# Output projection of both attention layers begun inside the steps of the last three head pairs, in a two-layer decoder trunk

**Trace summary.** One profiled execution on the slowest core, in us unless ns is written; L12 is line 12 of the kernel. 1 busy time (PEld: TensorE's weight loads), 2 busy tenths in 40 slices (PEclk: granted clock), 3 DMA queues, 4 the chain that ended last, 5 costly groups with the idle time before them and its releaser, 6 DMA issues.

```text
span 1610.1 us, 25524 instructions
## 1 busy us (share of the span) xinstructions
PE 1528.9 (95%) x8450; PEld 1304.9 (81%) x8450; DVE 1293.0 (80%) x1703; ACT 1114.3 (69%) x1442; POOL 78.4 (5%) x57
## 2 busy tenths in 40 slices
PE   7899988999987886999999999999999999999996
PEld 6899967999977765888888888888888888888885
DVE  5788765555548865999999999999999998998995
ACT  5555555334445654878878878878878878878874
POOL 1332100000000000000000000000000000000000
PEclk9999988999999998999999999999999999999999
DMA  9844335666612354999999999999999999999991
GB/s 266 212 140 142 105 106 178 187 182 184 171 52 78 119 185 166 392 386 377 395 380 366 391 384 363 392 386 347 408 384 350 403 386 352 401 386 353 397 392 67
DMA packets 226976, 455.34 MB, mean 283 GB/s; under 512 B 12832, under 2 KB 120496, under 8 KB 226928
## 3 DMA queue, kind: packets, MB, share of 16 engines
q1 hardware_dynamic: 222784, 439.52, 75.1%
q0 software_dynamic: 4144, 15.22, 3.8%
HBM read 445.52 MB, written 9.18 MB: 282 GB/s over the span
## 4 chain that ended last, share of the span: by engine, by line
PE 87%; DVE 7%; ACT 3%; DMA 2%; issue 1%; DVEq 0%; ACTq 0%; POOL 0%; POOLq 0%
PE ps L686 27%; PE ps L688 27%; PE ps L687 27%; PE ps L1049 2%; PE ps L765 2%; DVE w_lo L1370 2%; DMA big<-in_even_w_in 1%; ACT w_hi L1085 1%; DVE small L1436 1%; PE ps L780 1%; DVE z L1414 1%; PE ps L795 1%; PE ps L713 1%; DVE z L1433 1%; PE ps L991 0%
## 5 line engine op out<-in xcount | busy, mean ns | idle before, releaser
L1370 DVE TENSOR_TENSOR w_lo<-big,w_hi 128x1024 fp32r<-128x1024 f32 (+1 forms) x843 | 986.5, 1210 | 231.9 <-ACT w_hi L1085 155.5
L1311 ACT CAST w_hi<-big 128x1024 fp32r<-128x1024 f32 x672 | 693.7, 1056 | 137.5 <-PE ps L688 133.6
L686 PE MATMUL ps<-w_hi,m_hi 128*128 128x512 f32 (+1 forms) x1008 | 391.9, 389 | 4.6 <-DVE w_lo L1370 4.6
L687 PE MATMUL ps<-w_lo,m_hi 128*128 128x512 f32 (+1 forms) x1008 | 389.6, 386 | 0.0
L688 PE MATMUL ps<-w_hi,m_lo 128*128 128x512 f32 (+1 forms) x1008 | 389.5, 386 | 0.0
L686 PE MATMUL ps<-h_hi,w_hi 128*128 128x256 f32 (+1 forms) x824 | 239.6, 291 | 5.5 <-DVE w_lo L1370 4.2
L687 PE MATMUL ps<-h_lo,w_hi 128*128 128x256 f32 (+1 forms) x824 | 235.1, 285 | 0.0
L688 PE MATMUL ps<-h_hi,w_lo 128*128 128x256 f32 (+1 forms) x824 | 234.9, 285 | 0.0
L1085 ACT CAST w_hi<-big 128x1024 fp32r<-128x1024 f32 (+1 forms) x171 | 165.2, 980 | 96.2 <-PE ps L688 82.6
L686 PEld LDWEIGHTS ps<-w_hi,m_hi 128*128 128x128 f32 x1008 | 189.8, 188 | 43.6 <-issue 6.2
L688 PEld LDWEIGHTS ps<-w_hi,m_lo 128*128 128x128 f32 x1008 | 189.7, 188 | 38.4
(11 more groups left out here) (225 smaller groups left out, 1231.6 us busy)
## 6 DMA issues: line engine op xcount, KB each, us to landing
big<-in_odd_w_gate SPq DMA_DIRECT2D x112, 1024.0 KB, 7.3
big<-in_odd_w_up SPq DMA_DIRECT2D x112, 1024.0 KB, 7.6
big<-in_odd_w_down SPq DMA_DIRECT2D x112, 1024.0 KB, 7.5
big<-in_even_w_in SPq DMA_DIRECT2D x42, 512.0 KB, 4.0
big<-in_even_w_gate SPq DMA_DIRECT2D x22, 512.0 KB, 3.8
big<-in_even_w_up SPq DMA_DIRECT2D x22, 512.0 KB, 3.8
big<-in_even_w_down SPq DMA_DIRECT2D x22, 512.0 KB, 3.5
big<-in_w_out SPq DMA_DIRECT2D x20, 512.0 KB, 4.1
```

The lines of the kernel that those rows point to most:

```text
L686: mm(dst, a[0], b[0], start=start, stop=False, **kw)
L687: mm(dst, a[0], b[1], start=False, stop=False, **kw)
L1311: nc.scalar.copy(w_hi[:, slot, :], ring[s][:, (u % 2) * UNIT:(u % 2 + 1) * UNIT]).then_inc(s_hi, 1)
L1370: return V.tensor_tensor(dst, src, lead.bitcast(F32), ALU.subtract)
```

**Old kernel.**

| what | value |
|---|---|
| time, median of 3 | 1610.37 us |
| profiled execution: time, span | 1611.96 us, 1610.1 us |
| TensorE matmul busy | 1528.9 us (95%) |
| VectorE, ScalarE busy | 1293.0 us (80%), 1114.3 us (69%) |
| TensorE in the chain of work that ended last | 87% |
| layer 0: projection of pair 8 to the last output unit | about 197 to 250 us |
| layer 1: the same | about 563 to 612 us |

**Task.**

```python
for i in range(DEPTH):
    h = rmsnorm(x, mixer_norm[i])
    if i % 2 == 0:
        parts = split_cols(h @ even_w_in[j], [ATTN_W] * N_DIL + [ATTN_W, ATTN_W, CROSS_WIDTH])
        mix = mixer_dilated(parts[:N_DIL], parts[N_DIL], parts[N_DIL + 1], rel_bias)   # 16 heads, 3 branches
        qc = parts[N_DIL + 2]
    else:
        ...
        mix = mixer_dsa(q, c_kv, q_idx, k_idx, w_idx, odd_w_uk[j], odd_w_uv[j], rel_bias)   # 16 heads
    cross = cross_attention(qc, mem_n, w_mem_kv[i])                                     # 4 heads
    x = x + jnp.concatenate([mix, cross], axis=-1) @ w_out[i]
    h = rmsnorm(x, ffn_norm[i])
    x = x + swiglu(...)   # or moe_swiglu(...)
```

**Change tried.** Pair 7 and the two cross pairs get a step of their own form. The projection of the next pair comes first as before, but cross queries go to bank 6 (where the mixes go) instead of banks 3 and 4, and wait until the mix before them has been split into `m_lo`. Output units 0 and 1 run in the step of pair 7, 2 and 3 in that of pair 8, 4 to 6 in that of pair 9, 7 to 9 after it. Both transposes of these pairs use bank 5, so the second waits for the copy of the first. Weights of `w_out` are loaded and split from the step of pair 6 on, in the order of a table, and in layer 1 the key's copy (`e(1)`) stands ahead of the weight splits on ScalarE.

```diff
-OUT_IN_STEP = 5
+LATE = PAIRS - 1
+def late_units(l):
+    keys = [("pair", l, PAIRS, 0), ("out", l, 0), ("out", l, 1), ("pair", l, PAIRS + 1, 0)]
+    return keys + [("out", l, ch) for ch in range(2, NPAIR)]
+
+LATE_AT = {(0, 6, 0): 1, (0, 6, 1): 1, (0, 6, 2): 1, (0, 6, 3): 1, (0, 6, 4): 1, (0, 7, 0): 1, (0, 7, 1): 1,
+           (0, 8, 0): 1, (0, 8, 1): 1, (0, 8, 2): 1, (0, 9, 0): 1, (0, 9, 1): 1, (0, 9, 5): 4,
+           (1, 6, 0): 2, (1, 6, 5): 1, (1, 7, 0): 1, (1, 7, 1): 2, (1, 8, 0): 1, (1, 8, 1): 1, (1, 8, 2): 1,
+           (1, 9, 0): 1, (1, 9, 1): 1, (1, 9, 2): 1}
...
+        def one_bank(pair):
+            return pair.kind == "even" or pair.gs[-1] >= LATE
         def turned(pair, hh):
-            return ps[:, 5 if hh == 0 or pair.kind == "even" else 0 if pair.gs[-1] == NPAIR - 1 else 7, :]
+            return ps[:, 5 if hh == 0 or one_bank(pair) else 7, :]
+        def product_bank(pair, m):
+            return ps[:, 6 if pair.cross else pair.bank(m), 0:SEQ]
...
@@ project (TensorE)
-                if pair.l == 0 and m == 0 and norm is None:
-                    pe.wait_ge(S["third_read"], PAIRS if pair.cross else pair.g)
+                if pair.cross:
+                    pe.wait_ge(S["mix_lo"], pair.g)
+                elif pair.l == 0 and m == 0 and norm is None:
+                    pe.wait_ge(S["third_read"], pair.g)
...
@@ turn_probs (TensorE)
-                pe.wait_ge(S["probsT"], 2 * pair.g + 1 + (hh if pair.kind == "even" else 0))
+                pe.wait_ge(S["probsT"], 2 * pair.g + 1 + (hh if one_bank(pair) else 0))
...
@@ out_unit (TensorE)
                 if ch == 0:
-                    pe.wait_ge(s_at[l]["evacuated"], pair_at(l, NPAIR - 1).before() + 1)
+                    pe.wait_ge(s_at[l]["evacuated"], pair_at(l, PAIRS).before())
+                    pe.wait_ge(s_at[l]["scores_read"], 2 * PAIRS + 1)
...
@@ step (TensorE)
+                if isinstance(now.g, int) and now.g >= LATE:
+                    ahead = {LATE: (0, 1), LATE + 1: (2, 3), LATE + 2: (4, 5, 6)}[now.g]
+                    if nxt is not None:
+                        project(nxt, 0)
+                    if not now.cross:
+                        turn_values(now)
+                    out_unit(l, ahead[0])
+                    turn_probs(now, 0)
+                    out_unit(l, ahead[1])
+                    turn_probs(now, 1)
+                    for ch in ahead[2:]:
+                        out_unit(l, ch)
+                    if nxt is not None:
+                        scores(nxt)
+                    mix(now)
+                    return
...
@@ step (ScalarE), layer 1 and cross pairs
                     values()
+                    probsT(now, 0)
+                    e(1)
+                    hi_mat(aft, 0)
                     outs(hi, now, 0)
-                    probsT(now, 0)
-                    hi_mat(aft, 0)
-                    e(1)
                     e(2)
                     probsT(now, 1)
```

More of the change, by code:

```diff
@@ L168, in __init__ @@
                     add(("pair", l, g, m), m if l == 0 else 3 * (g % 2) + m)
[L169 to L172, removed]
+            for key in late_units(l):
+                if key[0] == "pair":
+                    add(key, (5, 0)[key[2] - PAIRS] if l == 0 else (0, 5)[key[2] - PAIRS])
+                else:
+                    add(key, (key[2] + 1) % SLOTS)
             if l == 0:
@@ L481, in outs @@
             if isinstance(now.g, int):
[L482 to L485, removed]
+                keys = late_units(now.l) + [("ffn", n) for n in range(4 if now.l == 0 else 0)]
+                first = sum(n for (l, g, k), n in LATE_AT.items() if l == now.l and (g, k) < (now.g, place))
+                for key in keys[first:first + LATE_AT.get((now.l, now.g, place), 0)]:
                     split_unit(0, 0, [U.at[key]])
@@ L521, in stream_loads @@
                         load_pair(Pair(l, i, par, span))
[L522 to L525, removed]
+                for key in late_units(l):
+                    if key[0] == "pair":
+                        load_pair(pair_at(l, key[2]))
+                    else:
+                        load(0, 0, [U.at[key]], w_o[l][:, key[2]:key[2] + 1, :])
             def mem_load(n):
@@ L735, in project @@
                 w = split(pair.idx, pair.span[0], pair.unit(m), kc, width(pair, m))
-                product(ps[:, pair.bank(m), 0:SEQ], w, src, kc, norm)
+                product(product_bank(pair, m), w, src, kc, norm)
             def turn_values(pair):
@@ L802, in out_unit @@
                 if ch == 0:
-                    pe.wait_ge(s_at[l]["evacuated"], pair_at(l, NPAIR - 1).before() + 1)
+                    pe.wait_ge(s_at[l]["evacuated"], pair_at(l, PAIRS).before())
+                    pe.wait_ge(s_at[l]["scores_read"], 2 * PAIRS + 1)
+                    if l == 0:
+                        pe.wait_ge(s_at[l]["third_read"], PAIRS)
+                    else:
+                        pe.wait_ge(s_at[l]["values"], PAIRS)
                 pe.wait_ge(s_at[l]["mix_lo"], ch + 2)
@@ L822, in p @@
                     for m in ms:
-                        if nxt is None:
-                            out_unit(l, m)
-                        elif m < nxt.mats:
+                        if m < nxt.mats:
                             project(nxt, m)
+                if isinstance(now.g, int) and now.g >= LATE:
[14 more added lines that the diff above has]
+                    return
                 p(0)
@@ L833, in step @@
                 turn_probs(now, 1)
-                if nxt is not None:
-                    scores(nxt)
+                scores(nxt)
                 p(4)
@@ L851, in stream @@
                 steps(l, pe, step)
-                for ch in range(OUT_IN_STEP, NPAIR):
+                for ch in range(LATE, NPAIR):
                     out_unit(l, ch)
@@ L1087, in hi_mat @@
             def hi_mat(pair, m):
-                if pair is not None and m < pair.mats:
+                if pair is not None and not pair.cross and m < pair.mats:
                     hi(pair.idx, pair.span[0], pair.unit(m), width(pair, m))
@@ L1131, in evac @@
                 dst = qT[:, pair.par, m, :] if m < pair.nbr else kT[:, pair.par, :] if m == pair.nbr else vT[:, :]
-                nc.scalar.copy(dst, ps[:, pair.bank(m), 0:SEQ]).then_inc(S["evacuated"], 1)
+                nc.scalar.copy(dst, product_bank(pair, m)).then_inc(S["evacuated"], 1)
             def exps(pair, hh):
@@ L1162, in step, with h @@
                 if now.kind == "even":
+                    def h(m):
+                        hi_mat(aft, m)
+                        outs(hi, now, m)
                     e(0)
                     values()
-                    hi_mat(aft, 0)
+                    h(0)
                     e(1)
                     exps(now, 1)
-                    hi_mat(aft, 1)
+                    h(1)
                     probsT(now, 0)
                     e(2)
-                    hi_mat(aft, 2)
+                    h(2)
                     e(3)
                     probsT(now, 1)
-                    hi_mat(aft, 3)
+                    h(3)
                     e(4)
-                    hi_mat(aft, 4)
+                    h(4)
                 else:
@@ L1192, in step @@
                 nc.scalar.copy(m_hi[:, bass.ds(now.g, 1), :].rearrange("p o n -> p (o n)"), ps[:, 6, 0:SEQ]).then_inc(S["mix_hi"], 1)
-                outs(hi, now, 3)
+                outs(hi, now, 5)
             def stream(l, done):
@@ L1465, in step, with low @@
                 head_probs(now, 0)
+                def low(m):
+                    lo_mat(aft, m)
+                    outs(lo, now, m)
                 if now.kind == "even":
-                    lo_mat(aft, 0)
-                    lo_mat(aft, 1)
+                    low(0)
+                    low(1)
                     head_probs(now, 1)
-                    lo_mat(aft, 2)
-                    lo_mat(aft, 3)
+                    low(2)
+                    low(3)
                 else:
@@ L1482, in step @@
                 if now.kind == "even":
-                    lo_mat(aft, 4)
+                    low(4)
                 dve.wait_ge(S["mix_hi"], now.g + 1)
@@ L1486, in step @@
                      m_hi[:, bass.ds(now.g, 1), :].rearrange("p o n -> p (o n)")).then_inc(S["mix_lo"], 1)
-                outs(lo, now, 3)
+                outs(lo, now, 5)
             def stream(l):
```

**Predicted.** TensorE was taken as the bound, with holes to fill. Layer 0 gains 8 us and pays about 5, net 3; layer 1 gains 5 and pays about 5, net 0 to 1; giving 1607.0 us, range 1601.5 to 1612.5.

**Effect.** New time over old: 1.0098, so slower.

The changed kernel is slower: 1626.95 us (median of 5 runs, 1621.76 to 1629.25) against 1610.37 us; over all runs the ratio is 1.0098 (95% interval 1.0078 to 1.0118). The forecast was 1607.0 us, between 1601.5 and 1612.5.

What follows compares the result with a forecast made beforehand.

Steps and rivals of the forecast that it cites:

- What bounds it: TensorE bounds both places where the change acts, with idle holes in the steps of pairs 7 and 8.
- the holes to be filled: Steps of pairs 7 and 8: filling every hole and ending the slow clock saves at best some 8 us (layer 0), 5 (layer 1).
- The new wait: Cross queries share bank 6 with the mix, so projecting pair 8 waits for pair 6's remainder, opening a new hole.
- Pays about 5: Per layer, about 5 us given back: layer 0 gains 8, net 3; layer 1 gains 5, net 0 to 1.
- The hole ahead of pair 8's projection: New TensorE hole of about 3 us in each layer, slightly more in layer 0, where one more split precedes the remainder.
- The hole ahead of pair 9's projection: New TensorE hole of 2 to 3 us, behind the reading of pair 8's scores.
- pair 9's step as free of holes: Step of pair 9: no holes, five output units taking 13.6 us, 2.7 each, at full clock.
- The lower clock: Slower case: each new hole slows the projection behind it, 2 to 3 us more for each of four; then about 1615 us.
- splits taken into pair 6's step of layer 1: Weight splits moved into pair 6's step fit layer 0 and cost layer 1 a microsecond or so.

**Why the prediction was wrong.**

**The main cause.** The change moved the queries of the cross pairs (8 and 9) to PSUM bank 6, where the mixes lie, and made their projection wait until VectorE had taken the remainder of the mix before it (`m_lo`). All four of these projections then started 0.10 us behind that remainder, after 3.8 and 2.6 us of idle TensorE in layer 0 and 3.8 and 5.3 us in layer 1, and three of the four then ran at a clock of 0.50 to 0.65 for 4.5 to 5.5 us in place of about 3.1. With the queries in banks 3 and 0, waiting for no remainder, and all else as changed, the kernel took 1608.47 us in place of 1626.95. The queries are written over the same columns as the mix, so their projection has to wait until ScalarE's copy and VectorE's remainder have both read it. Other columns of bank 6 would not have freed it by what the Trainium skill says on the page "PSUM — Partial Sum Buffer", section "PSUM bank collisions raise a hardware error": two engines may not access one bank in the same partitions at the same time, whichever columns they touch. No run here wrote to the bank without the wait; what the runs show is the price of waiting.

**What bounds it, and the holes to be filled: right.** The forecast saw idle stretches and a low clock in the steps of pairs 7 and 8 and put the gain at best at 8 us in layer 0 and 5 in layer 1. The changed kernel made some 10 and 6 us of it: of the old holes 6.3 and 4.6 us were filled, and by what is left of TensorE's busy time some 3.4 and 1.6 us of low-clock work went away (the transposes of pair 7's second head, the scores and the mix behind them took 4.4 us before and 2.4 after, layer 0). With other banks for the cross queries and two splits per step moved behind the remainder, the tails (from the copy of pair 6's mix to the first addition to the residual) became 7.7 and 2.0 us shorter than before. In layer 1 waits of 1.9, 0.6 and 2.4 us ahead of output units 0 and 2 and of pair 9's transposes stood there in place of the old holes.

**The new wait: right in kind.** The forecast named the wait of the cross projections for the remainder of the mix as what would give gains back.

**Its size: here the sum failed.** "Pays about 5" in each layer was the mis-sized term. In layer 0, TensorE's idle time in the tail rose from 7.3 to 9.8 us, in layer 1 from 5.2 to 12.6, although the old holes at the transposes of pairs 7 and 8 had almost all been filled. The new holes were 9.3 us in layer 0 (3.8 + 2.6 + 2.9) and 12.0 in layer 1 (3.8 + 5.3 + 2.9), and low-clock work behind them cost another 2.3 and 5.3 us (a projection took 5.46 us twice and 4.49 once in place of about 3.1, an output unit 4.59 in place of 3.0). That is 11.6 and 17.3 us in place of 5. Against these 28.9 us stand the gains of some 16, which leaves about the 12.5 us by which the two tails grew. So the gains held and the price was too low. Three things made it up:

- The hole ahead of pair 8's projection was put at about 3 us and took 3.8 in both layers; in layer 1, too, one more split stood ahead of VectorE's reading of the scores (two, 2.4 us, in place of one). The hole ahead of pair 9's projection was put at 2 to 3 us. In layer 0 it was 2.6, as forecast; in layer 1 it was 5.3, since two splits of output weights (2.4 us) had been placed ahead of VectorE's reading of the scores. Moving those behind the remainder, with bank 6 kept, halved that hole to 2.6 us, and the kernel took 1619.56 us.
- A third hole was not seen. The forecast took pair 9's step as free of holes and left it so. It was free of them (221.20 to 236.60 us in layer 0), though the row read for it, 236.60 to 250.20, holds the five output units behind that step. But it was free because the mix of pair 8 and two output units, 6.8 us, stood between pair 9's scores and the transposes of its probabilities, while the chain on the other engines, from the end of the scores to the first head's probabilities, took 5.9 us. With the mix and one unit left (4.0 us) and two splits ahead of the reading of the scores, that chain took 6.8 us (in layer 1 pair 9's scores ended at 603.0 us and the transposes began at 609.9): 2.9 us idle in both layers. With those splits moved behind the remainder 2.4 us were left, with the queries in either bank; but there the splits still stood in the chain, 2.35 us of them ahead of the scaling of the probabilities. How much of the hole is theirs stays open.
- The lower clock was told as the strongest way to the slower side, at 1615 us, and left out of the likeliest case; the kernel took 12 us more even than that. It came behind three of four projections. By itself it accounts for 7.6 us (2.3 in layer 0, 5.3 in layer 1); the longer holes are the larger part.

**The steps ahead of the tail: half seen.** One microsecond was allowed for splits taken into pair 6's step of layer 1. That step grew by 1.1 us, and by 0.8 with ScalarE's copy of the keys put back behind the weight splits. That copy ahead of the splits was not priced at all; it added 1.0 us over the five steps before, without any return seen there.

**What to carry to other kernels.**

- When work is moved out of a packed stretch to fill holes elsewhere, ask what latency it was covering where it stood: here a mix and two output units (6.8 us) hid the 5.9 us from scores to probabilities, and a mix and one unit (4.0 us) could not hide the 6.8 us that it took after the change.
- A buffer that is freed by the last item in another engine's queue is freed only after everything queued ahead of it; look at that queue in the step where the buffer is wanted. In layer 1, 2.4 us of weight splits and 3.0 us of score reading stood ahead of the remainder that freed bank 6 for pair 9's queries. Another bank was worth 18.5 us here, moving those splits 7.4. A later place for the cross projections in their step, with bank 6 kept, was not tried.
- Price a new hole ahead of a block of matmuls with the block at the lower clock as well, as a second case with its own chance.

**What the runs showed of the hardware.**

The same hole did not always bring the clock down. Behind 2.6 us of idle TensorE ahead of pair 9's projection in layer 0, the projection ran at 1.00 and took 3.1 us in the execution of the changed kernel, and at a mean of 0.68 and 4.3 us in that of the kernel with the splits moved, whose work up to there was the same. Behind both holes of 3.8 us ahead of pair 8's projection in the changed kernel, the clock was 0.50 over the whole projection, which took 5.5 us; behind the same hole in layer 0 of the kernel with the key's copy in its old place the projection took 4.6 us. The Trainium skill, page "TensorE: Matmul & The Clock Gate", Part 1, says that "the default state is throttled, and activity releases the throttle"; the rows agree, with 0.50 right behind idle time and 1.00 again in busy stretches that follow (output units of 3.0 us each, and 1.00 from 223.40 to 231.90 us), though one hole of 2.6 us left the clock at 1.00.
